# Residual adds between the phases moved from GpSimd to VectorE, right behind the normalisation

### What is the reference?

```python
def trunk(x, ...):
    for li in range(DEPTH):                     # DEPTH = 2
        g = norm_gains[li]
        hn = rms_norm(x, g[0])
        m = gmlp_mixer(hn, ...) if li % 2 == 0 else rglru_mixer(hn, ...)
        x = x + rms_norm(m, g[1])
        f = swiglu(rms_norm(x, g[2]), ffn_w_in[li], ffn_w_out[li])
        x = x + rms_norm(f, g[3])
```

### What does the change do?

In the three boundaries with a phase behind them, VectorE makes each residual add itself, directly after the scaling of the same tile and behind a wait for that scaling. GpSimd's 45 adds go away. The last output phase is left as it was.

```diff
             def normed(p, h, k, add=None):
 
+                if add is None and p < 3:
+                    add = res_ready
+
...
-            def residual(p):
-
-                for h in range(2):
-                    for k in range(KD):
-                        if h or k:
-                            x = xT[:, k, half(h)]
-                            pool.wait_ge(t_ready, count_t(p, h, k))
-                            pool.tensor_tensor(x, x, yt(k)[:, half(h)], ALU.add).then_inc(res_ready, 1)
-
...
-            residual(0)
             ffn_gate("FI0", 0)
...
-            residual(1)
             f0 = free0["RI"]
...
-            residual(2)
             ffn_gate("FI1", 1)
```

### Where does the old version spend its time?

The page is one execution under the profiler, slowest core; times in us unless marked ns, Lnnn a source line. Parts: engine busy times, 40 slices in busy tenths (PEclk is TensorE's granted clock), DMA queues, the critical chain, the costliest instruction groups (busy, mean ns, idle before and its releaser), DMA issues.

```text
span 1544.2 us, 27667 instructions
## 1 busy us (share of the span) xinstructions
PE 1507.0 (98%) x10866; PEld 1483.1 (96%) x10866; DVE 978.9 (63%) x1295; ACT 686.1 (44%) x1120; POOL 291.2 (19%) x260
## 2 busy tenths in 40 slices
PE   7999999999999999999999999998999999999997
PEld 7999999999999999999999998997989999999997
DVE  6454576766343788767753548858588867655444
ACT  5344432224343544555553434383553555554433
POOL 0100033333000312121200014519032121210002
PEclk9999999999999999999999999998999999999999
DMA  7322233222222112423242241212212323223211
GB/s 237 104 79 66 80 108 90 85 90 89 85 84 82 56 55 75 117 81 108 69 136 70 83 109 52 73 56 68 70 54 85 93 82 109 81 96 96 87 51 66
DMA packets 170507, 133.48 MB, mean 86 GB/s; under 512 B 4888, under 2 KB 147504, under 8 KB 170292
## 3 DMA queue, kind: packets, MB, share of 16 engines
q1 hardware_dynamic: 168756, 128.30, 27.5%
q0 software_dynamic: 1664, 3.95, 0.9%
HBM read 128.92 MB, written 3.29 MB: 86 GB/s over the span
## 4 chain that ended last, share of the span: by engine, by line
PE 86%; DVE 6%; POOL 3%; ACT 3%; issue 2%; DMA 0%; SPq 0%; ACTq 0%; DVEq 0%; POOLq 0%
PE ps L550 86%; DVE yb L1703 2%; DVE acc L1452 1%; POOL wide L2117 1%; ACT whi L986 1%; DVE hl L1483 1%; POOL xT L2072 1%; DVE hl L1751 0%; ACT wide L1396 0%; POOL sout L2116 0%; POOL s L2124 0%; DMA wide<-in_x_prompt_dram 0%; DVE acc L1462 0%; PE ps L612 0%; DVE wlo L1435 0%
## 5 line engine op out<-in xcount | busy, mean ns | idle before, releaser
L550 PE MATMUL ps<-hh,whi 128*128 128x288 f32 x2624 | 647.2, 299 | 17.6 <-ACT yb L1033 6.0
L550 PE MATMUL ps<-hh,wlo 128*128 128x288 f32 x2624 | 639.0, 296 | 0.0
L550 PE MATMUL ps<-hl,whi 128*128 128x288 f32 x2624 | 638.0, 296 | 0.0
L550 PEld LDWEIGHTS ps<-hh,whi 128*128 128x128 f32 x2624 | 449.4, 189 | 24.7 <-issue 13.3
L550 PEld LDWEIGHTS ps<-hh,wlo 128*128 128x128 f32 x2624 | 450.0, 189 | 0.0
L550 PEld LDWEIGHTS ps<-hl,whi 128*128 128x128 f32 x2624 | 449.6, 189 | 0.4
L1435 DVE TENSOR_TENSOR wlo<-stage,whi 128x1024 fp32r<-128x1024 f32 (+2 forms) x176 | 209.1, 1193 | 227.1 <-ACT whi L986 226.8
L986 ACT ACTIVATE whi<-stage 128x1024 fp32r<-128x1024 f32 (+2 forms) x176 | 174.0, 997 | 365.2 <-PE ps L550 359.3
L550 PE MATMUL ps<-eh,whi 128*128 128x288 f32 x512 | 151.6, 296 | 0.3 <-DVE wlo L1763 0.3
L550 PE MATMUL ps<-el,whi 128*128 128x288 f32 x512 | 151.1, 295 | 0.0
L550 PE MATMUL ps<-eh,wlo 128*128 128x288 f32 x512 | 150.6, 294 | 0.0
(11 more groups left out here) (194 smaller groups left out, 1657.9 us busy)
## 6 DMA issues: line engine op xcount, KB each, us to landing
stage<-in_ffn_w_in_dram SPq DMA_DIRECT2D x88, 512.0 KB, 4.0
stage<-in_ffn_w_out_dram SPq DMA_DIRECT2D x40, 512.0 KB, 3.8
stage<-in_gm_w_in_dram SPq DMA_DIRECT2D x32, 384.0 KB, 3.7
stage<-in_gm_w_in_dram SPq DMA_DIRECT2D x24, 512.0 KB, 3.8
stage<-in_gm_w_out_dram SPq DMA_DIRECT2D x24, 512.0 KB, 3.7
stage<-in_rg_w_in_dram SPq DMA_DIRECT2D x16, 512.0 KB, 4.0
stage<-in_rg_w_out_dram SPq DMA_DIRECT2D x8, 512.0 KB, 3.7
wide<-in_x_prompt_dram SPq DMA_DIRECT2D x2, 1024.0 KB, 7.4
```

Of the source, the lines that this page charges most:

```text
L550: return pe.matmul(out, w, x, start=start, stop=stop, skip_group_check=more)
```

### What were the times without the change?

| | before |
|---|---|
| median of 3 runs | 1546.88 us (1545.75 to 1547.44) |
| profiled execution, its time | 1545.7 us |
| its span in the trace | 1544.2 us |
| mean granted TensorE clock | 0.992 |
| TensorE matmul (PE) busy | 1507.0 us, 98% |
| VectorE (DVE) busy | 978.9 us, 63% |
| ScalarE (ACT) busy | 686.1 us, 44% |
| GpSimd (POOL) busy | 291.2 us, 19% |

### What happened to the run time?

Change in run time: -0.33%.

The changed kernel takes 1541.87 us (median of 8 runs, 1541.31 to 1542.61); the kernel before, run beside it, 1546.37 us (8 runs). The medians differ by 4.5 us, or 0.3%; the ratio of the two kernels is put at 0.9967, with a 95% interval of 0.9957 to 0.9978, so the kernel is faster clear of the noise. The profiled execution has a span of 1540.6 us, 3.6 less than before.

What follows compares the result with a forecast made beforehand. The prediction took VectorE's list, busy 36 of 41 us, to bound each boundary; VectorE's net 0.3 us and ScalarE's 0.6 us earlier release gave 0.5 to 0.9 us each, 2.3 in all: 1544.6 us, between 1542.0 and 1547.5.

Steps and rivals of the forecast that it cites:

- TensorE has little idle time to give: In the three boundaries TensorE idles 3.1 us of 41 (third: 4.8), so about 11 us is all that can be won.
- the slowdown of VectorE by GpSimd: In each boundary GpSimd's 1.04 us adds slow overlapping VectorE instructions; removing them was to give back 7.9 us.
- the sum for one boundary: VectorE's nearly even work plus ScalarE's earlier release, in list order: 0.5 to 0.9 us gained for each boundary.
- The step that nets VectorE's work: Per boundary, 7.6 us of added adds against 7.9 us given back: VectorE's work nearly even, minus 0.3 us.
- An add was taken as 0.54 us: Each of 14 or 15 VectorE adds a boundary: 0.43 us back to back plus 0.11 waiting for the scaling.
- The relief: VectorE time given back per boundary: accumulates 3.1 us, low parts 2.0, scalings, post-norm adds and splits 2.8; together 7.9.
- The earlier release of ScalarE: High parts no longer wait for GpSimd's add, bringing the third weight split and the banks' emptying about 0.6 us forward.
- its total of 2.3 us: Gain over all three boundaries together, from 0.5 to 0.9 us for each.
- The way to the other side: Only half of the 7.9 us comes back, VectorE some 3 us longer each boundary: 1552 us; slower by over 0.2%: 0.11.

### Why the prediction had the direction right and the size too small

The prediction said 1544.6 us, 2.3 us faster than the 1546.88 that it started from, with a range of 1542.0 to 1547.5. The kernel takes 1541.87 us, just below the range, and the gain against the kernel before in the same runs, 1546.37 us, is 4.5 us. The prediction gave more chance to a change within 0.2% (0.59) than to a gain of over 0.2% (0.30), and it was 0.3%.

**The main cause.** The gain comes from the three boundaries between phases: about 1.5 us from each, in two parts of equal size (the traces say 1.49, 1.51 and 2.30 us; on the third, see below). A boundary runs first through half 0 of the residual stream (288 columns) and then through half 1. Times are those of the first boundary.

1. In the loop over half 1, VectorE no longer stands behind GpSimd: 0.75 us. An accumulate of 128x576 that began while GpSimd was adding took 1.35 us and takes 0.75 now; the add that VectorE makes instead costs 0.49 us a tile, and a tile takes 2.02 us instead of 2.13. With the adds of half 1 alone on VectorE the loop's stretch shrank from 20.27 to 19.53 us, and the stretch of half 0 stayed at 16.04. With GpSimd made to add on a tile that nobody uses, beside VectorE's adds, VectorE's instructions took 5.4 us longer and the kernel 1569.84 us, where the kernel before took 1547.83 beside it.
2. In half 0, ScalarE's high parts are released sooner: 0.74 us. GpSimd's add lay between the scaling and the high part, and ScalarE's later weight splits stand behind that high part, in order. From scaling to high part it was 1.64 us, now 1.04. VectorE waited 0.38 us for such a split and 0.29 us for a high part; both waits are gone. Its relief from GpSimd wins nothing here, it just pays for the seven adds: without its waits VectorE's list up to the first scaling of half 1 took 17.62 us and takes 17.56. With VectorE's adds kept and the release passed on by GpSimd behind five clears of one column each, the latency was 1.82 us, the stretch of half 0 went back from 15.30 to 15.94 us (before: 16.04), and that of half 1 did not move (19.51 against 19.52). The kernel then took 1544.55 us, where the kernel before took 1548.50 beside it.

**What held.** That TensorE has little idle time to give and VectorE and ScalarE set the pace of a boundary; that the slowdown of VectorE by GpSimd is large and its removal pays for the adds: 7.9 us forecast, 7.7 measured in the first boundary by the durations (36.0 less 28.3). The page "SBUF — State Buffer" of the Trainium skill, section "Who interferes with whom", says that a VectorE instruction with two SBUF inputs contends with a GpSimd one that reads SBUF, that the ports they share are an exclusive lock, and that the order of issue decides which of the two blocks. The traces agree: the accumulate issued at 538.79 us ended at 540.14, 0.61 us after the end of GpSimd's add at 539.53. The first add of the boundary shows the other order: it came at 513.46 us while VectorE's split of 1.22 us, begun at 513.30, was running, and took 1.72 us instead of 1.0; this delays the high part of tile 1 in half 0.

**What failed: the sum for one boundary, 0.5 to 0.9 us, where 1.5 was measured.** Two terms of it were too small.

- The step that nets VectorE's work, 7.6 us of adds against 7.9 of relief, gave 0.3 us, and 0.8 was measured: without its waits VectorE's whole list took 33.8 us before (from the first scaling at 511.81 to TensorE's last wait at 548.12 us, less 2.5 us idle) and 32.9 after (511.69 to 546.51, less 1.9). Nearly all of it, 0.76 us, lies in half 1. An add was taken as 0.54 us, of which 0.43 were its back-to-back cost; but 0.43 is the distance of starts behind a scaling, and behind an add it is 0.37, so an add costs 0.49. The prediction also counted 14 adds where 15 were moved: 7.4 us, against the 8.1 that its own price gives for 15. The relief was summed by durations. Instructions of VectorE overlap by about 0.08 us where they run back to back, so what counts is the spacing of the starts; by that the relief is 7.4 + 0.8 = 8.2 us.
- The earlier release of ScalarE was taken as 0.6 us for the third weight split. That split came 0.79 us sooner behind the first scaling (7.51 us instead of 8.30), and the stretch of half 0 became 0.74 us shorter.

The forecast's own two terms make 0.9 us, which it had only as the top of its range for a boundary; its total of 2.3 us takes less than 0.8 of it. The measured ones, 0.8 and 0.7, make 1.5.

**What was not in it: the clock in the third boundary.** That boundary gained 2.30 us in the traces. Its first part, up to the first scaling of half 1, shrank by 1.48 us (20.94 to 19.46) where the first boundary's shrank by 0.73. Here TensorE waits for ScalarE to empty the banks, 3.70 us before and 2.94 now, and behind that wait its granted clock was low: 0.71 from 1121.85 to 1132.73 us before, 0.83 from 1119.81 to 1129.98 us after. The prediction had no term for it. The shorter wait is not what made the difference: with the adds of half 1 alone on VectorE the wait was 3.70 us as before, and yet the clock behind it was 0.83 (1121.95 to 1132.00 us) and this part took 20.12 us. With the release passed on behind two small clears the wait was shorter, 3.13 us, and the clock over the whole boundary as low as before, 0.92. So the third boundary's extra 0.8 us goes with a low clock in that one trace of the kernel before; against it, the trace after lost 1.7 us to a clock of 0.95 ahead of that boundary. What sets it from one execution to the next stays open.

**The way to the other side** (VectorE wins back only half of the slowdown: 1552 us) did not come: nearly all of it was won back, 7.7 us of the 7.9 counted.

### What carries over to other kernels?

Where GpSimd shares a boundary with a busy VectorE, price its help twice: by the time for which VectorE's two-input instructions stand behind it (7.7 us for 15 adds here, up to 0.6 us behind one add of 1.0 us), and by the latency that it puts into a chain (0.6 us more from scaling to high part), against 0.49 us for the add on VectorE itself. Sum VectorE's list by the spacing of the starts, not by the durations, and add terms that lie in different stretches of the list. Two half changes whose total times could not be told apart (1543.41 and 1543.44 us) were told apart by fixed marks in the traces: each shortened its own stretch by 0.73 or 0.74 us and left the other within 0.01 us.

### What did the runs show of the hardware?

- A GpSimd add does not stretch a VectorE instruction in proportion: four accumulates of 128x576 (0.75 us on their own) that began 0.27 or 0.28 us behind an add all ended 0.61 to 0.62 us after the add's end. Where GpSimd made two adds of 128x144 (0.63 us each) with a signal between them instead, it cost an accumulate of 128x576 only 0.23 us (0.98 against 0.75) instead of 0.60. 75 clears of one column on GpSimd in a boundary cost VectorE nothing: its accumulates stayed at 0.75 us.
- A wait of VectorE for its own instruction just before cost 0.12 us: the add that waits starts 0.55 us behind a scaling, where a low part that does not wait for it starts 0.43 us behind.
- More waits on VectorE went with a lower clock of TensorE behind them: with GpSimd adding beside VectorE's adds, the granted clock was 0.66, 0.80 and 0.65 in the last parts of the three boundaries, which took 10.1, 8.8 and 10.2 us instead of 7.0, 7.3 and 7.0 at 1.00. Of the 8.7 us by which the first boundary was longer than with the change alone, 3.1 are this.
